# Summing the gate part of w_ada on GpSimd in place of VectorE

## The edit

Two things. SyncE issues the third gate transfer behind chunk 4 and the fourth behind chunk 5, where both stood between chunk 3 and chunk 4. And the sum runs on GpSimd, right after its sets of zeros, as a multiplication in place and an addition for each block (15 operations), where VectorE had one fused operation for each (8 operations); VectorE's two calls are gone.

```diff
@@ -565,11 +565,11 @@
             for g in range(2):
                 sp.dma_start(gbuf[g], a["gate"][g]).then_inc(s_gr[g], 16)
             w_land(3)
-            for g in range(2, 4):
-                sp.wait_ge(s_ga, g - 1)
-                sp.dma_start(gbuf[g - 2], a["gate"][g]).then_inc(s_gr[g - 2], 16)
             for w in range(4, len(chunks)):
                 w_land(w)
+                if w in (4, 5):
+                    sp.wait_ge(s_ga, w - 3)
+                    sp.dma_start(gbuf[w - 4], a["gate"][w - 2]).then_inc(s_gr[w - 4], 16)
                 if w == 12:
                     sp.dma_start(wpt[:, :, :], a["w_pool"][0].rearrange("g c d -> c g d")).then_inc(s_wp, 16)
                     sp.dma_start(win[:, 0:W_IN], a["win"]).then_inc(s_win, 16)
@@ -622,6 +622,28 @@
             for i in range(2):
                 ins = g.memset(pp[i][:, 0:CP], 0.0)
                 link(ins)
+
+            def gate_rows(n):
+
+                at = gbuf[n % 2]
+                g.wait_ge(s_gr[n % 2], 16 * (n // 2 + 1))
+                if n == 0:
+                    g.wait_ge(s_csil, 1)
+                    g.wait_ge(s_row, 2)
+                for i in range(2):
+                    half, c = at[:, i * D:(i + 1) * D], csil[:, 2 * n + i:2 * n + i + 1]
+                    if n == i == 0:
+                        link(g.tensor_scalar(gacc, half, c, None, ALU.mult))
+                    else:
+                        link(g.tensor_scalar(half, half, c, None, ALU.mult))
+                        ins = g.tensor_tensor(gacc, gacc, half, ALU.add)
+                        if i == 0:
+                            link(ins)
+                ins.then_inc(s_ga, 1)
+                g.wait_ge(s_ga, n + 1)
+
+            for n in range(4):
+                gate_rows(n)
             for grp in range(4):
                 took(g, "u", grp)
                 if grp:
@@ -1931,23 +1953,6 @@
                 low1(k)
             lo(1)
 
-            def gate_ada(g):
-
-                dve.wait_ge(s_gr[g % 2], 16 * (g // 2 + 1))
-                if g:
-                    dve.wait_ge(s_ga, g)
-                for i in range(2):
-                    src, c = gbuf[g % 2][:, i * D:(i + 1) * D], csil[:, 2 * g + i:2 * g + i + 1]
-                    if g == i == 0:
-                        ins = v.tensor_scalar(gacc, src, c, None, ALU.mult)
-                    else:
-                        ins = v.scalar_tensor_tensor(gacc, src, c, gacc, ALU.mult, ALU.add)
-                    if i == 0:
-                        link(ins)
-                ins.then_inc(s_ga, 1)
-
-            gate_ada(0)
-            gate_ada(1)
             dve.wait_ge(s_trig, 16)
             took(dve, "kiw", 0)
             rope(kid[0:HD, :], kiw[0:HD, :], "kirot", 0, HD).then_inc(s_ki, 1)
@@ -1963,8 +1968,6 @@
             rope_qi(0)
             rope_qi(1)
             lo(1)
-            gate_ada(2)
-            gate_ada(3)
             rope_qi(2)
             rope_qi(3)
             rounds, marked = [0], [0] * 3
```

## The computation

```python
mod = einsum('bd,de->be', silu(c), w_ada) + b_ada       # w_ada: 1024 x 3072
shift, scale, gate = split(mod, 3)
h = rms_norm(x, norm_w) * (1 + scale) + shift
u_pool, g_pool, q, k, v, g_attn, qi, ki, wi = split(h @ w_in)
...                                                     # rope; index scores; top 256 keys; attention; pooling
x = x + gate * (concat([pool_out, attn_out]) @ w_out)   # the first use of gate is here
...                                                     # second block: conv and latent attention, gated FFN
```

## Where the time went without the edit

| what | value |
|---|---|
| time, median of 3 runs | 565.31 us (564.08 to 570.36) |
| profiled execution, its own time | 563.17 us |
| its span on the slowest core (core 5) | 561.4 us |
| cores' spans | 550.8 to 561.4 us |
| busy: PE, DVE, ACT, POOL | 88%, 65%, 41%, 21% |
| chain that ended last: PE, DVE, DMA | 73%, 16%, 6% |
| 66.2 to 82.8 us on core 5: PE busy, granted clock, DMA | 16.32 us, 1.00, 253 GB/s |
| 82.8 to 90.4 us on core 5: PE busy, granted clock, DMA | 3.88 us, 0.78, 141 GB/s |
| VectorE's gate sums (L1942, L1944) | 0.75 + 9.0 us, from 61.39 to 66.18 and from 78.00 to 84.2 us |
| VectorE idle behind them | 3.07 us, then 4.51 us, both until a product of TensorE |
| first two gate transfers | issued at 51.45 us, the quicker of the four took 7.4 us to land |
| ScalarE's first operation behind its wait for the whole gate sum (L831) | begins at 116.78 us |
| GpSimd between the start and 238 us | only small sets of zeros and waiting |

### One profiled run, no edit

How to read it: one execution, slowest core, us unless ns; L and a number is a source line. 1 busy time by engine, 2 the same in 40 slices (tenths; PEclk the granted TensorE clock), 3 DMA queues, 4 the chain that set the end, 5 groups by cost and what they waited for, 6 DMA issues and landing times.

```text
span 561.4 us, 6809 instructions; the slowest of 8 cores (550.8 to 561.4 us)
## 1 busy us (share of the span) xinstructions
PE 495.2 (88%) x2495; PEld 330.4 (59%) x2495; DVE 367.6 (65%) x841; ACT 227.5 (41%) x400; POOL 118.3 (21%) x117
## 2 busy tenths in 40 slices
PE   0657988999998999999999999866866999999995
PEld 0234664568876886455688899745435935444432
DVE  1651795569958997988258678899895463333233
ACT  3231314453334224757436554337664442222123
POOL 0000000000000164299720005826372000000000
PEclk9969798999899999699999999979776899999999
DMA  8993381204022242000061212960958299999900
GB/s 234 329 346 137 117 277 75 75 4 145 4 75 75 76 161 102 1 1 2 0 225 75 76 50 96 312 239 2 318 232 298 71 336 318 322 343 346 364 11 20
DMA packets 12209, 88.28 MB, mean 157 GB/s; under 512 B 1472, under 2 KB 2256, under 8 KB 4752
## 3 DMA queue, kind: packets, MB, share of 16 engines
q1 hardware_dynamic: 11616, 86.11, 45.2%
q0 software_dynamic: 560, 1.74, 1.1%
HBM read 87.58 MB, written 0.26 MB: 156 GB/s over the span
## 4 chain that ended last, share of the span: by engine, by line
PE 73%; DVE 16%; DMA 6%; ACT 2%; issue 2%; SPq 0%; DVEq 0%
PE ps L1171 11%; PE ps L1711 11%; PE ps L1173 10%; PE ps L1172 10%; DVE A L2204 5%; DMA raw<-in_stream_dram 4%; PE ps L1406 4%; PE ps L1434 3%; DVE A L2308 2%; PE ps L1717 2%; DMA R<-in_xT_dram 2%; PE ps L1309 2%; PE ps L1398 2%; PE ps L1198 2%; PE ps L1698 1%
## 5 line engine op out<-in xcount | busy, mean ns | idle before, releaser
L1171 PE MATMUL ps<-Bh,whi 128*128 128x512 f32 (+2 forms) x208 | 88.0, 423 | 9.7 <-DVE wlo L1804 6.7
L1173 PE MATMUL ps<-Bh,wlo 128*128 128x512 f32 (+2 forms) x208 | 83.8, 403 | 0.0
L1172 PE MATMUL ps<-Bl,whi 128*128 128x512 f32 (+2 forms) x208 | 83.7, 402 | 0.0
L1171 PEld LDWEIGHTS ps<-Bh,whi 128*128 128x128 f32 (+2 forms) x208 | 40.3, 194 | 26.4 <-issue 8.5
L750 ACT ACTIVATE whi<-raw 128x2048 fp32r<-128x2048 f32 (+2 forms) x19 | 34.0, 1790 | 46.1 <-DMA raw<-in_stream_dram 46.1
L1172 PEld LDWEIGHTS ps<-Bl,whi 128*128 128x128 f32 (+2 forms) x208 | 40.2, 194 | 9.8 <-issue 1.5
L1173 PEld LDWEIGHTS ps<-Bh,wlo 128*128 128x128 f32 (+2 forms) x208 | 39.8, 192 | 9.8 <-issue 0.8
L629 POOL COPY A<-A 128x1 f32<-128x1 f32 x4 | 2.7, 667 | 196.2 <-ACT A L870 179.1
L2204 DVE SCALAR_TENSOR_TENSOR A<-A,vec 128x66 f32<-128x66 f32 x108 | 38.9, 425 | 0.0
L1804 DVE TENSOR_TENSOR wlo<-raw,whi 128x2048 fp32r<-128x2048 f32 (+2 forms) x18 | 38.2, 2124 | 0.3 <-ACT whi L750 0.3
L1171 PE MATMUL ps<-Ar,whi 128*128 128x512 f32 x72 | 29.8, 414 | 6.7 <-DVE Ar L2248 5.2
(11 more groups left out here) (368 smaller groups left out, 1056.5 us busy)
## 6 DMA issues: line engine op xcount, KB each, us to landing
raw<-in_stream_dram SPq DMA_DIRECT2D x23, 1024.0 KB, 5.9
A<-in_stream_dram SPq DMA_DIRECT2D x6, 2048.0 KB, 24.7
A<-in_stream_dram SPq DMA_DIRECT2D x10, 1024.0 KB, 15.4
rawt<-in_stream_dram SPq DMA_DIRECT2D x5, 2048.0 KB, 21.2
Rf<-in_stream_dram SPq DMA_DIRECT2D x3, 2048.0 KB, 22.1
A<-in_gate_dram SPq DMA_DIRECT2D x4, 1024.0 KB, 10.2
Bhf<-in_stream_dram SPq DMA_DIRECT2D x2, 2048.0 KB, 23.0
Blf<-in_stream_dram SPq DMA_DIRECT2D x2, 2048.0 KB, 19.5
```

The costliest lines, as they stand in the source:

```text
L1171: mm(dst, wh, xh, start=start, stop=False)
L1172: mm(dst, wh, xl, start=False, stop=False)
L1173: return mm(dst, wl, xh, start=False, stop=stop)
```

## Expected

TensorE was taken to bound the kernel, with one hole of 3.72 us ahead of the turns; closing it would gain 1.5 to 3 us. Hence 565.3 - 3 = 562.3 us, range 559 to 565.5.

## On the chip

New time over old: 1.0051, so slower.

| what | before | after |
|---|---|---|
| time, median of 20 runs each | 567.91 us (564.08 to 573.03) | 569.66 us (566.49 to 573.78) |
| ratio to before, 95% interval | | 1.0051, 1.0027 to 1.0075 |
| span of the slowest core in the profile | 561.4 us | 569.2 us |
| first index product starts, mean of 8 cores | 90.6 us | 87.2 us |
| last index product starts, mean of 8 cores | 121.8 us | 123.2 us |

The kernel became half a per cent slower, where 3 us less had been forecast. In some executions one die or more ran with its clock held near 0.81 for a long stretch; ratios leave such runs out, and the experiments' index products are read only from cores that did not have it there.

What follows compares the result with a forecast made beforehand.

Steps and rivals of the forecast that it cites:

- the transfers: SyncE's queue: chunk 4 ahead of both gate transfers lands about 7 us earlier, so TensorE's turns can start near 83.7.
- VectorE's own time: VectorE loses 9.8 us of gate sums, worth nothing by itself because it waited for TensorE behind both parts.
- the gain of 3 us in the sum: At TensorE's hole before the turns: 2.8 us goes, gain held to 1.5 to 3 us by the first relu; 3 subtracted.
- GpSimd beside VectorE: While GpSimd sums the gate: both engines might slow each other; counted only in the slower case, not in 562.3 us.
- the slower side: Gate sum some 8 us late, near 122, ScalarE holding up TensorE: 569 us; chance 0.06 of over 1% slower.
- the estimate of 110: GpSimd's 15 gate-sum operations take an estimated 51 us, from 59 to 110, before ScalarE needs the sum near 114.

## Afterwards

### Why the prediction was wrong

**The main cause.** The new order of transfers closed TensorE's idle hole of 2 to 4 us ahead of the turns (the products with a rotation matrix) of the index queries, and the time won was lost again a few us later, at the second pair of index products. Two things hold TensorE up there, and each is enough alone. ScalarE converts weight chunk 5 before it takes the first relus of the index products, and TensorE waits for these relus. And GpSimd, at work on the gate sum, makes VectorE's operations on the index queries and scores last longer, and TensorE waits for those. The start of the last index product, mean over cores, shows it: 121.8 us in the kernel before, 121.4 in the kernel after (123.2 in its first profile, with a lowered clock), 120.3 with the sums left on VectorE, 120.7 with the sums on GpSimd and ScalarE's first relus moved ahead of the conversion of chunk 5, and 117.1 with both. Against the time of the kernel before, leaving the sums on VectorE gave a ratio of 0.9995 (0.9960 to 1.0030), and doing so with the relus ahead as well gave 0.9876 (0.9813 to 0.9939, from four runs). The relus ahead with the sums on GpSimd gave 0.9930 (0.9882 to 0.9977), but from three runs that other runs with as high a clock do not bear out: the mean span over cores is 556.4 us before, 554.5 there and 550.7 with both.

**Right: the transfers.** It was said that chunk 4 would come about 7 us earlier and the turns of the index queries would start near 83.7 us. ScalarE began to convert it at 77.25 in place of 84.08, and the turns started at 83.48.

**Right, but not for the whole reason: VectorE's own time.** The 9.8 us of sums taken off it were said to be worth nothing, as it waited for TensorE behind them. With the new order it made no difference that the runs can tell whether VectorE had the sums (0.9995) or they were gone from it and GpSimd did an eighth of them (0.9986). In the kernel after VectorE was hardly relieved: from 59 to 92 us it was busy for 23.5 us on core 3, as against 24.4 us on the same core before, because what was left to it lasted longer.

**The step that failed: the gain of 3 us in the sum.** The prediction saw that ScalarE converts chunk 5 ahead of the first relu and that this bounds the gain. It still put the gain at 1.5 to 3 us and took the upper end. With GpSimd idle, so by the transfers alone, the last index product came 1.5 us earlier and the time was the same within its interval (0.9995). Two things were sized too small. First, chunk 5 was to land as before, at 88.8 us. Its conversion began at 86.2 to 88.9 us over the cores of the kernel before and at 87.7 to 91.7 in the kernel after, where the last gate transfer is issued 0.4 us behind it: it took 4.8 to 7.5 us to land, against 4.8 to 6.1 before. With that gate transfer issued ahead of chunk 5 it was 4.6 to 5.9 us. Second, a wait can cost more than its length. With GpSimd's sums cut to an eighth, TensorE's wait at the second pair was 1.02 us on one core and 3.72 on another, and behind the long one the granted clock fell to 0.61 in the next 4 us, while behind the short one it stayed at 1.00, as it did behind waits of 2.13 and 2.39 us. In the kernel before, a lowered clock (0.78 from 82.8 to 90.4 us) had stood behind the old hole; there it fell behind the shortest hole, 1.92 us, as well, so length alone does not tell. On the late cores the hole and its lowered clock only moved, and the time is that of the slowest core.

**The second step that failed: GpSimd beside VectorE, put at nothing.** Sharing stood only in the sentence on the slower side, as a sum that would come too late. GpSimd was done at 106.9 us, well ahead of ScalarE's need near 114; the estimate of 110 was good and the danger was not there. What cost was the rope of the index queries: VectorE's addition of 0.69 us lasted 2.62 us beside GpSimd's addition, so TensorE's next product waited 0.9 to 1.8 us for it. The Trainium skill, page "SBUF — State Buffer", section "SBUF: two separate sides", states the rule for the port pair that the two engines share: whichever operation starts first holds it for its whole length, and "the other fully blocks". For GpSimd's addition the trace agrees: VectorE's addition begun at 86.29 ended at 88.91, just over half a us after GpSimd's of 85.99 to 88.36, while VectorE's products that read PSUM kept their 0.69 us. For GpSimd's multiplication it does not: beside the one of 88.46 to 91.62 VectorE's product of two SBUF operands ran from 89.00 to 90.43 and an addition from 91.19 to 91.88, so there the delay is 0.7 us or none. The price, with the relus moved ahead in both: 3.6 us on the last index product (120.7 against 117.1) and 3.8 us on the mean span over cores (554.5 against 550.7). The two ratios differ by half a per cent, but their intervals overlap. While the other hole stood, most of it was hidden in it: cutting GpSimd's sums to an eighth brought 1.0 us at that product (121.4 to 120.4), and taking them away altogether 1.1.

**Luck and the starting point.** The slower side was put at 569 us, and 569.66 was measured. That is chance: its reason, a gate sum 8 us late, did not occur. And the forecast started from a median of 3 runs, 565.31 us; over 20 runs the unchanged kernel took 567.91, above the whole range of 559 to 565.5.

**What stays open.** Why the kernel was slower by 0.5% in the first set of runs, and not merely no faster, is not shown. Its profile has a clock of 0.81 to 0.85 on all eight cores from 78 to 84 us, while TensorE had no pause, and a mean clock of 0.9244 over the runs; the last index product came 1.8 us later than in the second profile (123.2 against 121.4). In a later set the same kernel showed 1.00 there, a mean clock of 0.9392 like the kernel before, and a ratio of 1.0014 (0.9983 to 1.0046). The two intervals overlap. And the kernel before took 567.91 us in the first set and a median of 562.6 to 563.4 in the later ones, so whatever slowed that set slowed both kernels; the clocks of its runs there were not recorded. Whether the chip, the moment or the load brought the lower clock was not settled.

### What to carry to other kernels

When a transfer moves ahead, follow the freed engine to the next thing that each engine in its path has in its fixed order, and read its arrival on all cores, not on one: here the next conversion in ScalarE's order held TensorE by 1 to 3.7 us. Ask too what is now issued right behind the next transfer. Work given to GpSimd is not free for VectorE; it was paid for in VectorE's operations on SBUF operands, and it matters where VectorE's result is the next thing that TensorE needs. When two things can each cause a loss, take both away as well as each alone: here each alone brought about 1 us at the last index product and both together 4.3 us. The two reorderings, with no work moved between engines, made the kernel 1.24% faster.

### What the runs showed of the hardware

- In the kernel after, on core 3, GpSimd's multiplication of 128x1024 by a column took 2.84 to 3.16 us beside VectorE's usual load and 4.96 us when VectorE was at work on a 128x2048 subtraction; its addition took 2.37 to 2.66 us, and 4.09 us beside such a subtraction. Cut to 128 columns they took 0.60 and 0.46 us.
- VectorE's two-operand operations on SBUF (128x512, 0.69 us alone) lasted until about half a us after GpSimd's addition when they began inside it, 2.0 to 2.8 us on the cores of the kernel after. Inside GpSimd's multiplication they took 0.69 to 1.44 us.
- Four fused operations of 128x1024 on VectorE took 10.11 us in place of 5.2 with GpSimd at the same kind of work.
- Chunk 5 (1 MB) took 4.6 to 6.1 us to land with no transfer issued behind it, and 4.7 to 8.1 us, over cores and kernels, with one issued 0.4 us behind.
- The same kernel in the same execution starts its last index pair at 117.5 us on one core and at 124.2 on another. The later core started 0.9 us later, waited 4.1 us against 1.28, and had a clock of 0.57 for 8 us behind its waits.
